# More seven-product steps in a decoder block: a fourth step in five pairs, eight per half in the last projection

## The diff under test

In five of the sixteen pairs (1, 2, 5, 10 and 11) step 5 becomes an S step too, between steps 4 and 6. It has its own raw sums buffer and its own activation forms. The last projection has eight S steps per half instead of six. There the activations are staged one step further ahead, into three slots instead of two. A step whose predecessor is an S step splits its weights before it splits its sums, and TensorE takes that step's products without sums first. The copy of the sums now waits for the end of the earlier S step's high pass (`hi_used`) and its low split, not for the end of its low pass; the low split waits for that.

```diff
-FRONT_S = (((2, 4, 6),) * 3 + ((4, 6),) + ((2, 4, 6),) * 2 + ((4, 6),) * 2 + ((2, 4, 6),) * 4 + ((4, 6),) * 4)
+MORE_S = (2, 4, 5, 6)
+FRONT_S = ((2, 4, 6),) + (MORE_S,) * 2 + ((4, 6), (2, 4, 6), MORE_S) + ((4, 6),) * 2 + ((2, 4, 6),) * 2 + (MORE_S,) * 2 + ((4, 6),) * 4
-FORM_STEPS_X = (2, 4, 6)
+FORM_STEPS_X = (2, 4, 6, 5)
+FORM_STEPS_Y = (4, 6)
-DOWN_S = (3, 6, 9, 12, 15, 18)
+DOWN_S = (3, 5, 8, 10, 12, 14, 16, 18)
...
+        def follows_s(p, j):
+
+            return j in FRONT_S[p] and j - 1 in FRONT_S[p]
+
+        def raw_of(p, j):
+
+            return more_t_raw if follows_s(p, j) and not follows_s(p, j - 1) else t_pair[p][2]
...
             # ScalarE, front_split
                     act.wait_ge(t_step, turns * T_STEPS + T_STEPS)
+                    if follows_s(p, j):
+                        split(Chunk(FRONT_AT[p] + j))
                     if turns > 0:
-                        act.wait_ge(lo_used, front_s_before(p, j).count(1))
+                        act.wait_ge(hi_used, front_s_before(p, j).count(1))
+                        act.wait_ge(t_lo_done, turns)
...
             # ScalarE, last projection
             def stage(c):
                 if c >= 2:
-                    act.wait_ge(lo_used, down_chunk(c).count(-1))
+                    act.wait_ge(lo_used, down_chunk(c).count(-2))
                 k = c % DN * 2
-                copy(a_hi[:, c % 2], actT[:, k:k + 2, :]).then_inc(a_hi_staged, 1)
+                copy(a_slot_of[c % 3][0][:], actT[:, k:k + 2, :]).then_inc(a_hi_staged, 1)
...
                 split(chunk)
-                stage(c)
+                if c + 1 < 2 * DN:
+                    stage(c + 1)
...
             # VectorE, front_split
+                    if follows_s(p, j):
+                        split(Chunk(FRONT_AT[p] + j))
                     dve.wait_ge(t_hi_done, turns + 1)
+                    if turns > 0:
+                        dve.wait_ge(lo_used, front_s_before(p, j).count(1))
                     V.tensor_tensor(lo[:], raw[:].rearrange("p u n -> p (u n)"), hi[:].bitcast(F32),
                                     ALU.subtract).then_inc(t_lo_done, 1)
...
             # TensorE, a step of a pair
+                if follows_s(p, j):
+                    parts = sorted(parts, key=lambda part: part[2] >= 4)
                 begun = set()
                 for name, t, u in parts:
+                    if follows_s(p, j) and u >= 4:
+                        pe.wait_ge(t_hi_done, front_turns(p, j) + 1)
```

More of the change, by code:

```diff
@@ L252, in hybrid_block @@
         t_raw_x = at("t_raw_x", [P, 3, COLS], F32, R2 + AT + 8192)
[L253 to L256, removed]
+        x_pick = at("x_pick", [P, 4, 2, SEQ], F32, R2 + AT + 8192)
+        x_form_raw = at("x_form_raw", [P, 4, 4, P], F32, R2 + 6144)
+        x_form_hi = at("x_form_hi", [P, 4, 4, P], F32R, R3 + AT)
+        x_form_lo = at("x_form_lo", [P, 4, 4, P], F32R, R3 + AT + 8192)
         c_x = at("c_x", [P, 2, RT, COLS], F32, Z + VX + 8192)
@@ L260, in hybrid_block @@
                   at("late_t_raw", [P, 3, COLS], F32, R3 + 12288))
[L261 to L264, removed]
+        LATE_LO = Z + 2 * AT + 12288 + 2688
+        late_pick = at("late_pick", [P, 4, 2, SEQ], F32, LATE_LO)
+        late_form_raw = at("late_form_raw", [P, 4, 4, P], F32, R3 + 4096)
+        late_forms = (at("late_form_hi", [P, 4, 4, P], F32R, R3 + 18432),
+                      at("late_form_lo", [P, 4, 4, P], F32R, LATE_LO))
         cb2, cb3 = (at(n, [P, RT, COLS], F32, Z + VX + o) for n, o in (("cb2", 16384), ("cb3", 20480)))
@@ L295, in hybrid_block, with down_forms_of @@
         form_raw1 = at("form_raw1", [P, 12, P], F32, LATE)
-        a_hi, a_lo = at("a_hi", [P, 2, 2, SEQ], F32R, LATE_F), at("a_lo", [P, 2, 2, SEQ], F32R, LATE_F + AT)
+        a_slot_of = [(at(f"a_hi{b}", [P, 2, SEQ], F32R, hi), at(f"a_lo{b}", [P, 2, SEQ], F32R, lo))
+                     for b, (hi, lo) in enumerate(((LATE_F, LATE_F + AT), (LATE_F + 2048, LATE_F + AT + 2048),
+                                                   (R1 + 4096, R1 + 6144)))]
         ND = len(DOWN_S)
-        down_form_hi = at("down_form_hi", [P, 4 * ND, P], F32R, LATE_F + 4096)
-        down_form_lo = at("down_form_lo", [P, 4 * ND, P], F32R, LATE_F + AT + 4096)
+        ND_MAIN = min(ND, 6)
+        down_form_hi = at("down_form_hi", [P, 4 * ND_MAIN, P], F32R, LATE_F + 4096)
+        down_form_lo = at("down_form_lo", [P, 4 * ND_MAIN, P], F32R, LATE_F + AT + 4096)
+        down_more = [at(n, [P, 8, P], F32R, R1 + 8192 + 4096 * k) for k, n in enumerate(["down_more_hi", "down_more_lo"])]
+        def down_forms_of(part, d):
+            if d < ND_MAIN:
+                return (down_form_hi, down_form_lo)[part][:, 4 * d:4 * d + 4, :]
+            return down_more[part][:, 4 * (d - ND_MAIN):4 * (d - ND_MAIN) + 4, :]
         down_form_raw = at("down_form_raw", [P, 2, 4, P], F32, R1)
-        assert 4 * ND * P * 4 <= AT - 4096
+        assert 4 * ND_MAIN * P * 4 <= AT - 4096 and ND <= ND_MAIN + 2
         g_final = at("g_final", [P, D], F32, LATE)
@@ L325, in hybrid_block @@
         ss_y = at("ss_y", [P, RT, NB + 1], F32, s + 2592)
-        assert s + 2632 <= nc.sbuf_usable_end, (s + 2632, nc.sbuf_usable_end)
+        more_t_raw = at("more_t_raw", [P, 3, COLS], F32, s + 2688 + 8192)
+        SPARE = s + 2688
+        assert SPARE == LATE_LO
+        assert SPARE + 8192 + 6144 <= nc.sbuf_usable_end, (SPARE, nc.sbuf_usable_end)
         A_IN, WK, INT, EMC = 0, 2, 3, 4
@@ L610, in late_x_forms @@
                 steps = lambda t: t[:].bitcast(F32).rearrange("p (g k) t -> p g k t", g=4)[:, 1:4, 0:2, :]
-                nc.gpsimd.tensor_tensor(out=late_pick[:], in0=steps(xT_hi), in1=steps(xT_lo),
+                nc.gpsimd.tensor_tensor(out=late_pick[:, 0:3], in0=steps(xT_hi), in1=steps(xT_lo),
                                         op=ALU.add).then_inc(late_form_step, 1)
-                pool.wait_ge(late_form_step, 1)
+                own = slice(2 * FORM_STEPS_X[3], 2 * FORM_STEPS_X[3] + 2)
+                nc.gpsimd.tensor_tensor(out=late_pick[:, 3], in0=xT_hi[:, own, :].bitcast(F32),
+                                        in1=xT_lo[:, own, :].bitcast(F32), op=ALU.add).then_inc(late_form_step, 1)
+                pool.wait_ge(late_form_step, 2)
                 for n in range(2):
@@ L617, in late_x_forms @@
                                             op=ALU.subtract).then_inc(late_form_step, 1)
-                pool.wait_ge(late_form_step, 3)
+                pool.wait_ge(late_form_step, 4)
                 nc.gpsimd.tensor_tensor(out=late_form_raw[:, :, 2, :], in0=late_form_raw[:, :, 1, :],
                                         in1=late_pick[:, :, 0, 0:P], op=ALU.subtract).then_inc(late_form_step, 1)
-                pool.wait_ge(late_form_step, 4)
+                pool.wait_ge(late_form_step, 5)
                 nc.gpsimd.tensor_tensor(out=late_form_raw[:, :, 3, :], in0=late_form_raw[:, :, 2, :],
@@ L741, in front_split @@
                     act.wait_ge(t_step, turns * T_STEPS + T_STEPS)
+                    if follows_s(p, j):
+                        split(Chunk(FRONT_AT[p] + j))
                     if turns > 0:
-                        act.wait_ge(lo_used, front_s_before(p, j).count(1))
-                    hi, _, raw = t_pair[p]
+                        act.wait_ge(hi_used, front_s_before(p, j).count(1))
+                        act.wait_ge(t_lo_done, turns)
+                    if p == FRONT and j == FRONT_S[p][0]:
+                        act.wait_ge(x_form_lo_done, 2)
+                    hi, raw = t_pair[p][0], raw_of(p, j)
                     copy(hi[:], raw[:].rearrange("p u n -> p (u n)")).then_inc(t_hi_done, 1)
-                split(Chunk(FRONT_AT[p] + j))
+                if not follows_s(p, j):
+                    split(Chunk(FRONT_AT[p] + j))
             def front_out(p, b):
@@ L916, in _ @@
                         act.wait_ge(h_squared, RT * H)
-                        act.wait_ge(late_form_step, 5)
+                        act.wait_ge(late_form_step, 6)
                         copy(late_forms[0][:], late_form_raw[:]).then_inc(x_form_hi_done, 1)
@@ L1048, in ffn_turn @@
                         stage(0)
+                        stage(1)
                     else:
@@ L1076, in down_split @@
                         act.wait_ge(down_form_step, 3 * (d + 1))
-                        copy(down_form_hi[:, 4 * d:4 * d + 4, :], down_form_raw[:, d % 2]).then_inc(
-                            down_form_hi_done, 1)
+                        copy(down_forms_of(0, d), down_form_raw[:, d % 2]).then_inc(down_form_hi_done, 1)
                     act.wait_ge(t_step, turns * T_STEPS + T_STEPS)
-                    act.wait_ge(lo_used, s_chunk_before(c).count(1))
+                    act.wait_ge(hi_used, s_chunk_before(c).count(1))
+                    act.wait_ge(t_lo_done, turns)
                     copy(t_hi[:], t_raw[:].rearrange("p u n -> p (u n)")).then_inc(t_hi_done, 1)
                 split(chunk)
```

(55 more changed lines are left out.)

## What the kernel has to compute

```python
h = rmsnorm(x, norm_mix[l])
proj = jnp.einsum('bsd,de->bse', h, w_in[l])       # q, k, v, gates, convolution inputs
...
act = jax.nn.silu(jnp.einsum('bsd,df->bsf', hf, w_gate[l])) * jnp.einsum('bsd,df->bsf', hf, w_up[l])
x = x + jnp.einsum('bsf,fd->bsd', act, w_down[l])
```

## The kernel as it stood

| | before |
|---|---|
| median of three runs | 1688.99 us (1688.64 to 1689.12) |
| profiled execution | 1687.64 us, span 1685.9 us |
| TensorE busy | 1673.1 us, 99% |
| VectorE busy | 1442.3 us, 86% |
| ScalarE busy | 917.1 us, 54% |
| DMA queue of the weights, share of 16 engines | 58.5% |
| granted TensorE clock, mean | 0.998 |

### One profiled run, no edit

How to read it: one execution, slowest core, us unless ns; L and a number is a source line. 1 busy time by engine, 2 the same in 40 slices (tenths; PEclk the granted TensorE clock), 3 DMA queues, 4 the chain that set the end, 5 groups by cost and what they waited for, 6 DMA issues and landing times.

```text
span 1685.9 us, 19898 instructions
## 1 busy us (share of the span) xinstructions
PE 1673.1 (99%) x7524; PEld 1384.7 (82%) x7524; DVE 1442.3 (86%) x1270; ACT 917.1 (54%) x795; POOL 67.6 (4%) x66
## 2 busy tenths in 40 slices
PE   9999999999999999999999999999999999999997
PEld 7888888888888888888888888888888888888886
DVE  6988557689899998888986499999999999898987
ACT  6655444455545555555544466565656555655554
POOL 1000111300000000000000000000000000230000
PEclk9999999999999999999999999999999999999999
DMA  9465556566577555555556556566565656566653
GB/s 377 155 218 201 176 178 189 179 197 237 200 215 243 210 199 200 201 198 197 197 184 222 179 194 202 200 199 200 200 200 200 203 201 203 189 206 217 224 193 108
DMA packets 124496, 340.88 MB, mean 202 GB/s; under 512 B 7436, under 2 KB 7564, under 8 KB 123784
## 3 DMA queue, kind: packets, MB, share of 16 engines
q1 hardware_dynamic: 122592, 334.68, 58.5%
q10 hardware_dynamic: 1832, 5.22, 1.1%
HBM read 333.60 MB, written 2.10 MB: 199 GB/s over the span
## 4 chain that ended last, share of the span: by engine, by line
PE 95%; DVE 2%; issue 1%; ACT 0%; ACTq 0%; DMA 0%; POOL 0%; POOLq 0%; DVEq 0%; SPq 0%
PE ps L1974 13%; PE ps L1975 13%; PE ps L1981 13%; PE ps L2277 9%; PE ps L2279 9%; PE ps L2283 8%; PE ps L2360 4%; PE ps L2361 4%; PE ps L2365 4%; PE ps L1902 4%; PE ps L1903 4%; PE ps L1911 4%; PE ps L2002 1%; PE ps L2003 1%; PE ps L2010 1%
## 5 line engine op out<-in xcount | busy, mean ns | idle before, releaser
L658 ACT ACTIVATE w_hi<-w_raw 128x2048 fp32r<-128x2048 f32 (+1 forms) x311 | 588.4, 1897 | 336.7 <-issue 120.3
L1148 DVE TENSOR_TENSOR w_lo<-w_raw,w_hi 128x2048 fp32r<-128x2048 f32 x307 | 706.5, 2304 | 71.6 <-ACT w_hi L658 70.0
L1974 PE MATMUL ps<-w_hi,xT_hi 128*128 128x512 f32 x570 | 222.2, 390 | 0.0
L1975 PE MATMUL ps<-w_hi,xT_lo 128*128 128x512 f32 x570 | 221.9, 389 | 0.0
L658 ACT ACTIVATE t_hi<-t_raw 128x1536 fp32r<-128x1536 f32 x55 | 81.9, 1489 | 128.1 <-PE ps L2283 91.8
L1981 PE MATMUL ps<-w_lo,xT_hi 128*128 128x512 f32 x570 | 150.2, 389 | 0.0
L2277 PE MATMUL ps<-w_hi,fT_hi 128*128 128x512 f32 x356 | 140.8, 396 | 0.8 <-DVE w_lo L1148 0.8
L2279 PE MATMUL ps<-w_hi,fT_lo 128*128 128x512 f32 x356 | 138.8, 390 | 0.0
L1981 PEld LDWEIGHTS ps<-w_lo,xT_hi 128*128 128x128 f32 x570 | 106.9, 188 | 22.3 <-DVE w_lo L1148 0.2
L1974 PEld LDWEIGHTS ps<-w_hi,xT_hi 128*128 128x128 f32 x570 | 107.0, 188 | 22.1
L1975 PEld LDWEIGHTS ps<-w_hi,xT_lo 128*128 128x128 f32 x570 | 107.0, 188 | 22.1
(11 more groups left out here) (450 smaller groups left out, 3091.6 us busy)
## 6 DMA issues: line engine op xcount, KB each, us to landing
w_raw<-in_w_in SPq DMA_DIRECT2D x126, 1024.0 KB, 4.9
w_raw<-in_w_gate SPq DMA_DIRECT2D x88, 512.0 KB, 3.7
w_raw<-in_w_up SPq DMA_DIRECT2D x88, 512.0 KB, 4.6
w_raw<-in_w_down SPq DMA_DIRECT2D x44, 1024.0 KB, 5.1
w_raw<-in_w_branch_b SPq DMA_DIRECT2D x16, 1024.0 KB, 5.1
w_raw<-in_w_branch_a SPq DMA_DIRECT2D x16, 1024.0 KB, 5.2
w_raw<-in_w_out SPq DMA_DIRECT2D x16, 1024.0 KB, 5.1
late<-nat ACTq DMA_DIRECT2D x6, 448.0 KB
```

What stands on the lines that cost most here:

```text
L658: copy = lambda o, i, **kw: nc.scalar.activation(o, i, ACT.Copy, **kw)
L1148: V.tensor_tensor(w_lo[:, chunk.split, :], w_raw[:, chunk.raw, :], w_hi[:, chunk.split, :].bitcast(F32), ALU.subtract).then_inc(lo_split, 1)
L1974: T.matmul(ps[:, banks[name], :], tile(0, t), moving(0, u), start=begins, stop=False)
L1975: last = T.matmul(ps[:, banks[name], :], tile(1, t), moving(0, u), start=False, stop=False)
```

## Expected

The prediction took TensorE, busy for 99% of the span, to bound the kernel nearly everywhere. From 1688.99 us it took 6.1 us of matmuls and added 1.0 us of waits: 1683.9 us, range 1682.4 to 1686.2.

## On the chip

Run time stayed within half a per cent, up by 0.21%.

| | before | after |
|---|---|---|
| median of 20 runs | 1688.28 us (1687.36 to 1689.12) | 1691.85 us (1690.06 to 1694.24) |
| ratio | | 1.0021 (95% interval 1.0015 to 1.0027) |
| profiled execution, span | 1685.9 us | 1692.3 us |

A forecast was written before the change was run, and what follows sets the result against it.

The forecast's parts named there:

- 6.1 us of matmuls saved: Pairs and last projection: 27 matmuls fewer, three per added S step, at 0.225 us each, save 6.1 us.
- 1 us of new waits: Whole kernel: waits for VectorE add about 1 us in all, since its buffered lead takes in most of its lag.
- What a removed product is worth: Each added S step drops one product, three matmuls of 0.225 us, shortening the end directly if VectorE keeps up.
- The fourth step fits into a pair: Pairs: VectorE's 4.25 us of new work fits its 5.8 us idle of 39.5, about 0.9 us left.
- the lag: Last projection, first half, steps 8 to 18: VectorE falls behind by 1.0 to 1.5 us in each of six rounds.
- the lead: Last projection: buffers let VectorE run roughly a step ahead, about 6 us, taking in most of its falling behind.
- The named way to a slower kernel: Last projection: no lead when step 8 begins, so six rounds cost 1.45 us each, 8.7 us; kernel 1691.6 us.

## Looking back

### Why the prediction was wrong

**The main cause: a wait that the sum did not have.** The forecast was 1683.9 us, from 6.1 us of matmuls saved less 1 us of new waits, and the kernel came out at 1691.85 us, 3.6 us slower than before. The change makes ScalarE wait, ahead of its copy of pair 3's first high sums (the high part of step 4's weight sums), until VectorE has made the low parts of the activation forms for pairs 3 to 11, because the raw forms, enlarged from three steps to four, lie in those sums' buffer. The copy of step 4's weights stands behind that wait, so TensorE stood idle for 3.32 us and then ran seven matmuls at half clock; pair 3 (a pair is eight chunks of weights) grew from 44.15 to 49.15 us. Put into the kernel before by itself, this one wait cost 3.92 us (1691.93 against 1688.01 us); with the sums in a buffer of their own, and no wait, the changed kernel took 1687.09 us, 4.76 us less. That is about half of the 8.7 us between the forecast change (5.1 us faster) and the measured one. The forecast counted VectorE's added work stage by stage and never asked which buffers the larger forms overlay; pair 3 was in no term, since its S steps are the same as before.

**What a removed product is worth was right, but not all of it arrived.** The forecast priced a removed product at three matmuls of 0.225 us. Pair 2 gained 0.68 us from its added step, as computed. Pairs 5, 10 and 11 gained 0.47 us each, because each S step (a chunk done with seven products instead of eight) from pair 3 to 11 became 0.05 us longer, 4.81 instead of 4.76 us. Over 27 such steps that is 1.4 us. It comes with the new place of those low forms: with the places of high and low forms exchanged, the steps took 4.87 us. Pair 1 gained 0.42 us for another reason, which the next paragraph gives.

**The fourth step fits into a pair: right in four pairs of five.** The forecast found 5.8 us of idle time of VectorE in a pair for 4.25 us of new work. It read that from a window of 39.5 us, 2 us shorter than a pair; over the whole of pair 11, 41.48 us, the idle time before was 5.8 us too. In pair 11 VectorE is now busy for 39.43 of 41.01 us, and TensorE, busy throughout, does not wait. In pair 1 the new step took 5.01 us instead of 4.76: VectorE ended the low part of its sums at 126.05 us, and TensorE, ready for it some 0.1 us earlier, took it up at 126.10 us.

**The last projection: the lag was right, the lead was not.** The forecast had VectorE fall behind by 1.0 to 1.5 us in each round of two steps in the first half, and it does by 1.35 us (11.55 against 10.20 us). It also held that the buffers allow a lead of about 6 us, and put the waits at about 1 us. At step 8, where the dense stretch begins, VectorE was 1.47 us ahead. The waits began at step 11, a round and a half later, and each of the steps 11 to 15 became 0.63 to 0.71 us longer, although the profile shows only 0.3 to 0.4 us of idle time in each. In all the first half lost 3.9 us: it grew by 2.51 us although two steps saved 1.36 us. In steps 9 to 15 VectorE was busy for 39.28 of 39.49 us. The second half, with no forms to make, kept pace as forecast and fell by 1.74 us. On balance the eight steps cost 0.8 us; with six put back the last projection was 1.2 us shorter.

**The named way to a slower kernel came close to the time by luck.** With no lead at step 8 and 8.7 us of waits in the last projection, the forecast gave 1691.6 us, and 1691.85 us was measured. But those waits came to 3.9 us, and the rest came from places that it did not name.

**Without the wait there would still have been little gain.** With it gone, the difference to before is within its uncertainty (0.9996, 0.9986 to 1.0005). Of the 6.1 us, 3.9 went into waits for VectorE in the last projection and 1.4 into the dearer S steps; pair 3 kept 0.5 us and pair 1 0.25 us as well.

**What stays open.** In the profiled execution of the changed kernel pair 7, which has no new S step, took 44.41 us instead of 42.16, since VectorE waited 4.69 us there for a copy of shifted rows by DMA, against 1.46 us before:

```profile
533.47 2.36 DVE L1403 TENSOR_TENSOR late<-late,tap 128x1024 f32<-128x1024 f32 x2 [4.69 <-DMA late<-cb]
```

In three further executions with the same pairs (high sums moved, six steps in the last projection, forms exchanged) pair 7 took 42.27 to 42.37 us. So that delay, and 0.45 us more in pair 8 behind it, was seen in the one execution of 1694.07 us alone and seems not to come with the change; its cause was not tried.

### What to carry to other kernels

When a change makes a buffer larger, list what it now overlays and which engine must wait for whom, and price that wait where it stands: all that its engine does behind it is late too, here the weights' copy that TensorE needed. A stage is judged by its own pace, work of each engine per round, and the lead with which a dense stretch begins is read from the trace, as the time from the end of the slower engine's part of a step to the moment the faster one comes to it, not from the number of slots.

### What the runs showed that was not expected

- A short idle time of TensorE can cost more than its length. After 3.32 us the next matmuls ran at a granted clock of 0.50; in another kernel, after 2.82 us, some began at full pace and the clock then fell, to 0.53 in the window behind; after 2.84 us in a third it stayed full. The times of kernels with this wait spread more than without it: 1690.06 to 1694.24 us for the changed kernel, 1690.16 to 1693.0 us for the wait alone, and 1686.95 to 1687.31 us in nine of ten runs without it. In the changed kernel the spread goes largely with the mean granted clock of the run: the eight runs at 0.999 took 1690.06 to 1691.14 us, the four at 0.996 took 1692.76 to 1693.45 us. For the wait alone that is less clear, with 1690.16 to 1693.0 us at 0.998. Where in an untraced run the clock fell was not seen.
- Where a stationary operand lies can change the pace of matmuls. Around those on the late low forms at their new place matmuls began 232 and 234 ns apart instead of 227, with weight loads of 188 ns as before, and with the high forms at that place a step took 4.87 us. The place lies behind all buffers of the kernel before. What it is about the place was not tried.
- What an operation of VectorE loses to GpSimd depends on which of them began first. In the last projection's first half GpSimd makes forms beside VectorE's round:

```profile
1502.43 2.19 POOL L668 TENSOR_TENSOR down_form_raw<-actT 128x256 f32<-128x256 f32 x1 [6.02 <-DVE down_form_lo L1832]
1504.70 2.39 POOL L671 TENSOR_TENSOR down_form_raw<-down_form_raw,actT 128x128 f32<-128x128 f32 x1
1507.16 0.78 POOL L674 TENSOR_TENSOR down_form_raw<-down_form_raw,actT 128x128 f32<-128x128 f32 x1
```

The low split of the sums, begun at 1502.27 us before the first of these, kept its 1.75 us. The low split of the weights, the activations' and the first sum began while one of the three was under way and had 0.69, 0.39 and 0.39 us to go; they became 0.55, 0.26 and 0.25 us longer. GpSimd lost too: the second operation took 0.47 us where VectorE beside it read PSUM (at 1451.61 us), and 2.39 us here.
